# Square sums on TensorE, tables during the first loads and low halves on VectorE in an eight-core encoder block

## The chip, the cores and the metric

One Trainium2 chip, all eight cores. Each core computes 256 of the 2048 output positions; nothing is exchanged between cores. The time is that of the slowest core on the device, in microseconds (us). A profile shows one execution on its slowest core, here core 2.

## The reference

One layer over x (1 x 2048 x 1024, float32), then a last RMSNorm:

```
mod = silu(c) @ w_ada + b_ada -> sh1, sc1, gt1, sh2, sc2, gt2
h = rms(x, g_mix) * (1 + sc1) + sh1
u, p = split(h @ w_in)                      # 512 + 512 channels
y = gelu(S5 scan of u: 32 groups of 16 channels, 64 complex states)
y_ssm = (y @ w_glu + b)[val] * sigmoid(gate)
y_pool = (window means 2/4/8/16 of p, minus p) @ w_pool, scaled
x = x + gt1 * concat(y_ssm, y_pool) @ w_out
h = rms(x, g_ffn) * (1 + sc2) + sh2
v, g = split(h @ w_up); g = causal conv of width 3
x = x + gt2 * ((silu(g) * v) @ w_down)
out = rms(x, g_fin)
```

## The kernel before, in words

P = 128 partitions, KD = 8 blocks of 128 channels. Every float32 product is three fp32r matmuls: high and low half of the weight by high and low half of the data (`three`, L1297). A high half is a rounding copy on ScalarE, a low half the difference of raw and high on another engine.

The first half of the program computes u for the 2048 positions up to the core's last (it needs them for the state at the start of its own 256), in 16 tiles of 128 positions (NTILE = 16). For tile n: SP loads x_raw (`load_x`, L330; two buffers, freed by `x_lo`), ScalarE casts x_h (`x_high`, L436), VectorE makes x_l (`x_low`, L892), TensorE runs 24 matmuls of 512 columns (`u_tile`, L1350) into bank n % 6, and VectorE writes `u_out(n)` (L920): bank times the position's 1/rms plus a bias row. The norm's scale is applied behind the matmul: a1 = (1 + sc1) * g_mix is folded into the weights wu_h and wu_l, 1/rms comes per position from `stat`, in three windows of tiles, 0 to 3, 4 to 7 and 8 to 15 (`window_start` L911, a root on ScalarE, `window_end` L916). The sums of squares come from ScalarE's `squares(n)` (L442): it squares a second copy of the tile, x_row, which has positions on the partitions, with an accumulated sum for each, and then issues the load of x_row n + 2 on its own queue. The 16 loads of x_row have 512 KB each.

a1 comes from `scale_sums` (L886, VectorE): eight 512 KB pieces of w_ada, each multiplied by a broadcast silu(c) and summed along the row. The shift sh1 comes from column matmuls on TensorE (`shift_sums`), where 4 quadrants of 32 output rows run beside each other, and is turned into columns by `part_cols` (L1313). `u_bias` (L1377) multiplies the shift with wu as 8 full matmuls, `own_norm` (L1384) sums the squares of the core's own 280 positions as 8 full matmuls.

Between the tiles VectorE computes the tables of powers of the SSM's decay (`prep_steps`, `prep_angles`, `prep_powers`, `prep_tables`, `first_weights`, `all_weights`, `base_levels`), and, in the last tiles, 16 rounds of powers (`powers_parts`, `powers_sum`), which TensorE transposes (`flip_powers`, in ROUNDS of tiles 11 to 15) and ScalarE copies to `e` (`e_copy`). `in_step` makes the input maps from b_in. `pool_in` (L1390), 96 matmuls of 280 columns for the pool branch, stands behind tile 10 and swaps two banks that ScalarE's `pool_out` empties. The order of every engine's work is written out by hand; VectorE's is in L1043 to L1110, with the dictionary `behind` for the rounds, ScalarE's in the loop `for n in range(NTILE)` (L536), SP's queue in L353 to L390. An engine works in order, so that a wait of one instruction holds everything behind it.

After the tiles come the state matmuls (L1438), the state by chunks, the y of the S5, GLU, pooling, the output projection, the second norm and the feed-forward network (NF = 22 blocks). Their weights come as 82 units of 512 KB through a ring of four buffers (`load_unit`, `unit_high` L463). The low half of units 0 to 3 and of units from `unit_d(0)` = 20 on is VectorE's (`unit_low`, L988); of units 4 to 19 it is GpSimd's (L706), and so are the low halves of the mixed channels (`mix_low`, L781). GpSimd also makes half of the output map `cl` from c_in and the pooling sums.

Of the kernel before, what the change touches and what calls it, by code (L numbers as in the profile page):

```python
# [24 lines left out]
P = 128  # L25
# [98 lines left out]
def build(nc, I):  # L124
# [27 lines left out]
    tbase, tbase2 = (at(n, 6 + 4 * i, [P, G, BASE]) for i, n in enumerate(("tbase", "tbase2")))  # L152
    lc, ls = (at(n, 15 + 2.375 * i, [P, NM, G]) for i, n in enumerate(("lc", "ls")))
# [7 lines left out]
    def col(name, i=0, n=1):  # L161
# [8 lines left out]
    xr = [at(f"x_row{i}", 93.25 + 4 * i, [P, D]) for i in range(2)]  # L170
# [4 lines left out]
    csl = at("c_silu", 135.25, [P, D])  # L175
# [10 lines left out]
    tbase_tmp = [at(f"tbase_tmp{i}", o, [P, G, BASE // 2]) for i, o in enumerate((137.3125, 148.25))]  # L186
# [69 lines left out]
    x_hi, x_lo, u_mm, u_ev, bias_mm, sq_row, root_in, root = (sem(n) for n in (  # L256
        "x_hi", "x_lo", "u_mm", "u_ev", "bias_mm", "sq_row", "root_in", "root"))
    own_sqr, own_raw, own_mm, own_full, hp_hi, hp_lo, p_mm, p_ev, pt_ready = (sem(n) for n in (
        "own_sqr", "own_raw", "own_mm", "own_full", "hp_hi", "hp_lo", "p_mm", "p_ev", "pt_ready"))
    ring_hi, ring_lo_p, ring_lo_d = (sem(n) for n in ("ring_hi", "ring_lo_p", "ring_lo_d"))  # L260
# [33 lines left out]
    ROUNDS = {11: range(0, 3), 12: range(3, 6), 13: range(6, 9), 14: range(9, 12), 15: range(12, 16)}  # L294
# [24 lines left out]
    def _(sp):  # L319
        sp.dma_start(cols[:], I["cols"]).then_inc(ld_cols, 16)  # L320
        sp.dma_start(csl[:], I["c"].to_broadcast([P, D])).then_inc(ld_csl[0], 16)

        def load_ada(i):

            if i >= NADA:
                sp.wait_ge(ada_sc, i - NADA + 1)
            src = I["w_ada"][0, i] if i < KD else I["w_adr"][0, i - KD]
# [12 lines left out]
        def load_mac(n):  # L340
# [8 lines left out]
            src = I["w_ada"][1, n - 3 * KD] if n >= 3 * KD else I["w_adr"][1 + n // KD, n % KD]  # L349
# [20 lines left out]
        sp.dma_start(xo[:], I["xo"]).then_inc(ld_xo, 16)  # L370
        load_x(6)

        sp.wait_ge(ada_sc, KD)
# [10 lines left out]
        load_x(12)  # L384
        for i in range(2):
            sp.dma_start(c_in[i][:], I["ssm"][:, 2 + i]).then_inc(ld_c, 16)
        for n in range(13, NTILE):
            load_x(n)

        sp.wait_ge(it_ready, CH)  # L390
        for part in range(2):
            gs = slice(part * G // 2, (part + 1) * G // 2)
            sp.wait_ge(*((u_mm, NTILE) if part else (x_lo, NTILE)))
            for i in range(2):
# [23 lines left out]
        sp.dma_start(csl2[:], I["c"].to_broadcast([P, D])).then_inc(ld_csl[1], 16)  # L418
# [16 lines left out]
    def _(act):  # L435
# [22 lines left out]
        def own_squares():  # L458
            act.wait_ge(ld_xo, 16)
            act.wait_ge(ada_sh, KD)  # L460
            A.activation(own_sq[:], xo[:], ACT.Square).then_inc(own_sqr, 1)
# [17 lines left out]
        act.wait_ge(ld_csl[0], 16)  # L479
# [1256 lines left out]
```

## Time and profile before

| | us |
|---|---|
| median of 3 runs (544.61 to 550.6) | 548.12 |
| the profiled execution | 549.4 |
| its span, first to last instruction, core 2 | 547.7 |
| spans of the eight cores | 536.6 to 547.7 |
| TensorE busy in the span | 465.0 |
| VectorE busy | 353.0 |
| ScalarE busy | 215.5 |
| GpSimd busy | 84.6 |

PE is TensorE, PEld its weight loads, DVE VectorE, ACT ScalarE, POOL GpSimd, SP SyncE, which issues nearly all loads. A float32 matmul that isn't fp32r stands as two records. A matmul's duration overlaps that of the next; the distance of two starts is its price. In square brackets stands the idle time of the engine before an instruction, and who ended it.

### The profile page before, as it was taken

Reading aid. Unit: us, or ns where it says so; the run is one execution under the profiler, and the core shown is the slowest. Engines: PE = TensorE matmul, PEld = TensorE weight load, DVE = VectorE, ACT = ScalarE, POOL = GpSimd, SP = SyncE. Lnnn points to the kernel's source line nnn. Section 1 sums busy time; section 2 is a strip of 40 time slices with the busy share of each in tenths; the row PEclk is TensorE's granted clock in tenths of the full one; section 3 lists DMA queues with packets and bytes.
Section 4 is the critical chain, followed back from the end, with each engine's and each line's share of the span. In section 5 each row is a group of like instructions: output and inputs, shape, how many; then the busy total and the mean of one; then the engine's idle time right before and its main releaser. Section 6 shows DMA issues by size and latency. Waiting matters only on the chain.

```text
span 547.7 us, 9507 instructions; the slowest of 8 cores (536.6 to 547.7 us)
## 1 busy us (share of the span) xinstructions
PE 465.0 (85%) x3176; PEld 405.4 (74%) x3176; DVE 353.0 (64%) x738; ACT 215.5 (39%) x340; POOL 84.6 (15%) x85
## 2 busy tenths in 40 slices
PE   0099996794798998869898993899999999999994
PEld 0077675584676896248766792899999999999993
DVE  2688854894999588763310116678788776676753
ACT  1234528833233205002741334443444434444343
POOL 2000000000000498500843562000000000000000
PEclk9999999897888888758687997899999999999995
DMA  7999894483011407734949632067676665665402
GB/s 237 319 287 294 266 270 153 115 205 147 35 39 38 117 1 207 246 60 118 357 129 344 244 121 100 1 238 274 224 264 232 231 192 166 190 197 180 156 1 77
DMA packets 31023, 96.83 MB, mean 177 GB/s; under 512 B 7104, under 2 KB 8256, under 8 KB 30464
## 3 DMA queue, kind: packets, MB, share of 16 engines
q1 hardware_dynamic: 28384, 88.36, 50.6%
q10 hardware_dynamic: 2592, 7.87, 4.7%
q8 instruction: 26, 0.43, 0.3%
q14 instruction: 21, 0.17, 0.1%
HBM read 91.89 MB, written 1.05 MB: 170 GB/s over the span
## 4 chain that ended last, share of the span: by engine, by line
PE 53%; DVE 15%; DMA 13%; issue 7%; SPq 5%; ACT 5%; DVEq 1%; ACTq 0%
PE bank L1639 12%; PE bank L1299 10%; PE bank L1300 10%; PE bank L1301 10%; DMA x_row<-xr 5%; DMA mod_raw<-w_adr 4%; SPq L410 4%; DMA wu_raw<-wu 3%; PE bank L1438 3%; PE bank L1309 2%; ACT x_row L445 1%; DVE t_tmp L980 1%; DVE t_buf L985 1%; DVE scratch L823 1%; DVE t_buf L977 1%
## 5 line engine op out<-in xcount | busy, mean ns | idle before, releaser
L467 ACT CAST w_h<-w_raw 128x1024 fp32r<-128x1024 f32 x82 | 84.6, 1048 | 65.8 <-PE bank L1301 48.9
L1299 PE MATMUL bank<-h_h,w_h 128*128 128x258 f32 (+1 forms) x352 | 100.5, 285 | 8.2 <-DVE h_l L1243 8.2
L1301 PE MATMUL bank<-h_h,w_l 128*128 128x258 f32 (+1 forms) x352 | 100.2, 285 | 0.0
L1300 PE MATMUL bank<-h_l,w_h 128*128 128x258 f32 (+1 forms) x352 | 100.1, 284 | 0.0
L992 DVE TENSOR_TENSOR w_l<-w_raw,w_h 128x1024 fp32r<-128x1024 f32 x66 | 79.6, 1221 | 18.4 <-ACT w_h L467 18.4
L1299 PEld LDWEIGHTS bank<-h_h,w_h 128*128 128x128 f32 x352 | 67.9, 193 | 8.6 <-issue 8.6
L1300 PEld LDWEIGHTS bank<-h_l,w_h 128*128 128x128 f32 x352 | 68.0, 193 | 0.0
L1301 PEld LDWEIGHTS bank<-h_h,w_l 128*128 128x128 f32 x352 | 67.6, 192 | 0.0
L1367 PE MATMUL bank<-wu_h,x_h 128*128 128x512 f32 x120 | 51.5, 430 | 5.6 <-ACT x_h L440 5.6
L1639 PE MATMUL bank<-hid_h,w_h 128*128 128x256 f32 x176 | 49.8, 283 | 2.4 <-DVE w_l L992 2.4
L1639 PE MATMUL bank<-hid_h,w_l 128*128 128x256 f32 x176 | 49.8, 283 | 0.0
L1639 PE MATMUL bank<-hid_l,w_h 128*128 128x256 f32 x176 | 49.8, 283 | 0.0
L1368 PE MATMUL bank<-wu_l,x_h 128*128 128x512 f32 x120 | 49.5, 413 | 0.0
L709 POOL TENSOR_TENSOR w_l<-w_raw,w_h 128x1024 fp32r<-128x1024 f32 x16 | 37.9, 2375 | 44.1 <-ACT w_h L467 44.0
L1639 PEld LDWEIGHTS bank<-hid_h,w_h 128*128 128x128 f32 x176 | 33.7, 191 | 2.6 <-issue 2.6
L1367 PEld LDWEIGHTS bank<-wu_h,x_h 128*128 128x128 f32 x120 | 24.3, 203 | 13.2 <-issue 8.7
L1372 PE MATMUL bank<-wu_h,x_l 128*128 128x512 f32 x120 | 32.8, 410 | 1.5 <-DVE x_l L894 1.5
L1639 PEld LDWEIGHTS bank<-hid_h,w_l 128*128 128x128 f32 x176 | 33.7, 192 | 0.0
L1639 PEld LDWEIGHTS bank<-hid_l,w_h 128*128 128x128 f32 x176 | 33.7, 191 | 0.0
L726 POOL TENSOR_TENSOR cl<-c_in,x 128x512 f32<-128x512 f32 x4 | 4.2, 1055 | 181.1 <-PE bank L1410 181.1
L1372 PEld LDWEIGHTS bank<-wu_h,x_l 128*128 128x128 f32 x120 | 23.1, 198 | 6.6 <-issue 2.3
L1368 PEld LDWEIGHTS bank<-wu_l,x_h 128*128 128x128 f32 x120 | 24.4, 203 | 4.8 <-issue 0.2
(303 smaller groups left out, 915.3 us busy)
## 6 DMA issues: line engine op xcount, KB each, us to landing
w_raw<-units SPq DMA_DIRECT2D x82, 512.0 KB, 4.8
mod_raw<-w_adr SPq DMA_DIRECT2D x24, 512.0 KB, 9.3
x_raw<-xu SPq DMA_DIRECT2D x16, 512.0 KB, 7.5
x_row<-xr ACTq DMA_DIRECT2D x14, 512.0 KB, 6.6
ada<-w_ada SPq DMA_DIRECT2D x8, 512.0 KB, 10.8
ada<-w_adr SPq DMA_DIRECT2D x8, 512.0 KB, 9.2
mod_raw<-w_ada SPq DMA_DIRECT2D x8, 512.0 KB, 5.3
x_own<-xo SPq DMA_DIRECT2D x2, 1120.0 KB, 12.0
```

Of the source, the lines that this page charges most:

```text
L410: sp.dma_start(tm[s * H:(s + 1) * H, gs, s * H:], kern[rows, :, 0:P - s * H]).then_inc(ld_tm[q], 16)
L467: A.copy(wh[u % NH][:], raw[u % NR][:]).then_inc(ring_hi, 1)
L709: TT(wl[u % NH][:], raw[u % NR][:], wh[u % NH][:].bitcast(F32), ALU.subtract).then_inc(ring_lo_p, 1)
L992: TT(wl[u % NH][:], raw[u % NR][:], wh[u % NH][:].bitcast(F32), ALU.subtract).then_inc(ring_lo_d, 1)
L1299: T.matmul(out, sh, mh, start=first, stop=False)
L1300: T.matmul(out, sh, ml, start=False, stop=False)
L1301: return T.matmul(out, sl, mh, start=False, stop=last)
L1367: T.matmul(ps[n % 6][:], xh[n % 2][:, k], wuh[:, k], start=k == 0, stop=False)
L1368: T.matmul(ps[n % 6][:], xh[n % 2][:, k], wul[:, k], start=False, stop=False)
L1372: last = T.matmul(ps[n % 6][:], xl[n % 2][:, k], wuh[:, k], start=False, stop=k == KD - 1)
L1438: last = T.matmul(ps[r % 4][:, g % 4 * P:(g % 4 + 1) * P], ee[:, h, g, :], us[:, h, g, :], start=h == 0, stop=h == 1)
L1639: last = T.matmul(o, s[u % NH][:, ks], m[j % 2][:], start=j == 0 and k % 2 == 0 and n == 0, stop=j == NF - 1 and n == 2, skip_group_check= ...
```

## The change

1. The scale sums go to TensorE (`scale_sums`, `scale_columns`); the broadcast load of c and its Silu go.
2. The loads of x_row go. ScalarE squares x_raw in two halves (`sq_x`), TensorE adds them over the channels with 8 matmuls of 32 output rows (`sum_rows`), ScalarE copies the row sums out (`rows_out`), and one matmul with one column turns them into a column (`sum_column`). Both stand inside `u_tile`. The windows become five.
3. VectorE begins with the tables, and `scale_in`, `weights_low` and `x_low(1)` stand between the steps of its exponential; `in_step` and the bases come ahead of the rounds. Tiles 10 to 15 hold the flips, `pool_in` stands behind tile 9, with banks U_BANK.
4. The bias and the own norm are summed in four quadrants and spread by one matmul each; ScalarE copies between.
5. SP's queue: `load_x(n)` waits for `sq_hi` too, x 9 and up are behind b_in, c_in is behind the last square sums.
6. All low halves of the ring and `mix_low` go to VectorE.

```diff
-        if u < U_GLU:
-            return ring_lo_d, u + 1
-        return (ring_lo_d, U_GLU + u + 1 - U_DVE) if u >= U_DVE else (ring_lo_p, u + 1 - U_GLU)
+        return ring_lo, u + 1
-    ROUNDS = {11: range(0, 3), 12: range(3, 6), 13: range(6, 9), 14: range(9, 12), 15: range(12, 16)}
+    ROUNDS = {10: range(0, 2), 11: range(2, 4), 12: range(4, 7), 13: range(7, 10), 14: range(10, 13), 15: range(13, 16)}
+    U_BANK = (0, 1, 2, 3, 4, 6) + tuple((n - 6) % 5 for n in range(6, NTILE))
+    SUM_BANK, SCALE_BANK = 5, 6
+    WINDOW = ((0, 4), (4, 8), (8, 12), (12, 14), (14, 16))
...
 SP:
         def load_x(n):
             if n >= 2:
                 sp.wait_ge(x_lo, n - 1)
+                sp.wait_ge(sq_hi, 2 * n - 2)
...
-        load_x(7)
-        for u in range(U_GLU):
+        for u in range(2):
+            load_unit(u)
+        load_x(7)
+        for u in range(2, U_GLU):
             load_unit(u)
-        for n in range(8, 12):
-            load_x(n)
+        load_x(8)
         sp.wait_ge(own_full, KD)
         for i in range(2):
             sp.dma_start(b_in[i][:], I["ssm"][:, i]).then_inc(ld_b, 16)
-        load_x(12)
+        for n in range(9, NTILE):
+            load_x(n)
+        sp.wait_ge(sq_mm, 2 * NTILE)
         for i in range(2):
             sp.dma_start(c_in[i][:], I["ssm"][:, 2 + i]).then_inc(ld_c, 16)
-        for n in range(13, NTILE):
-            load_x(n)
...
 ScalarE:
         def squares(n):
-            act.wait_ge(ld_xr[n % 2], 16 * (n // 2 + 1))
-            A.activation(xr[n % 2][:], xr[n % 2][:], ACT.Square, accum_out=stat[:, 0, n:n + 1]).then_inc(sq_row, 1)
-            if n + 2 < NTILE:
-                act.wait_ge(sq_row, n + 1)
-                A.dma_start(xr[n % 2][:], I["xr"][:, n + 2, :]).then_inc(ld_xr[n % 2], 16)
+            for h in range(2):
+                if n:
+                    act.wait_ge(sq_mm, 2 * n + h - 1)
+                A.activation(sq_x[h][:], xraw[n % 2][:, KD // 2 * h:KD // 2 * (h + 1)], ACT.Square).then_inc(sq_hi, 1)
+        def rows_out(n):
+            act.wait_ge(sq_mm, 2 * n + 2)
...
+            A.copy(sum_row[n % 2][:, 0:P + n], ps[SUM_BANK][:, 0:P + n]).then_inc(sq_ev, 1)
...
+        for n in range(2, NTILE):
+            x_high(n)
+            if n == 5:
+                window_root(0)
+                part_columns(0)
+            if n == 7:
+                half_root(orow[3][:], orow[2][:], OWN_ROOT)
...
+            squares(n)
+            if n == 4:
+                part_rows(0)
+            if n == 5:
+                bias_row()
+            if n == 6:
+                own_rows()
+            if n == 10:
+                for m in range(4):
+                    pool_out(m)
+            for r in ROUNDS.get(n - 1, ()):
+                e_copy(r)
+            rows_out(n)
+            if n == 4:
+                power_tables()
+                weight_tables()
+            if n == 5:
+                bias_out()
+                own_squares()
+            if n == 7:
+                unit_high(0)
+                unit_high(1)
+                own_scaled(range(4))
+            if n == 8:
+                own_high(0)
+                own_scaled(range(4, KD))
+                own_high(1)
+                unit_high(2)
+                unit_high(3)
...
 VectorE:
+        prep_steps()
+        dve.wait_ge(consts, 2)
+        TT(pick[:], ident[:, 0:P:4 * H], ident[:, 2 * H:P:4 * H], ALU.add).then_inc(pick_ready, 1)
+        prep_angles()
+        prep_powers([nothing] * 8 + [scale_in, nothing, weights_low, lambda: x_low(1)])
+        x_low(2)
+        prep_tables()
+        first_weights()
+        x_low(3)
+        all_weights()
+        base_start()
+        base_levels(range(0, 2))
+        x_low(4)
+        window_start(0, 4)
+        base_levels(range(2, 4))
+        x_low(5)
+        window_end(0, 4, 1)
+        base_levels(range(4, 5))
+        dve.wait_ge(bias_ready, 1)
+        for n in range(4):
+            u_out(n)
+        x_low(6)
+        own_start()
+        own_end()
+        x_low(7)
+        own_normed()
+        unit_low(0)
+        unit_low(1)
+        own_low(0)
+        x_low(8)
+        unit_low(2)
+        unit_low(3)
+        own_low(1)
+        window_start(4, 8)
+        dve.wait_ge(tab_ready, 2)
+        dve.wait_ge(ld_b, 32)
+        in_step(0)
+        in_step(1)
+        window_end(4, 8, 3)
+        u_out(4)
+        u_out(5)
         x_low(9)
...
+        behind = {1: [(x_low, 11)], 3: [(x_low, 12)], 5: [(window_start, 8, 12)], 6: [(window_end, 8, 12, 4), (u_out, 8), (x_low, 13)],
+                  7: [(u_out, 9)], 8: [(u_out, 10)], 9: [(x_low, 14), (u_out, 11)], 11: [(window_start, 12, 14)],
+                  12: [(window_end, 12, 14, 5), (x_low, 15), (u_out, 12)], 13: [(u_out, 13)]}
...
+        for t in range(KS):
+            unit_low(U_GLU + t)
...
         for t in range(KS):
+            if t:
+                unit_low(U_OUT + t - 1)
             dve.wait_ge(sig_r, t + 1)
...
+            mix_low(t, 5 + t)
...
 TensorE:
+        def sum_rows(n):
+            for h in range(2):
+                pe.wait_ge(sq_hi, 2 * n + h + 1)
+                if n and h == 0:
+                    pe.wait_ge(sq_ev, n)
+                for q in range(4):
+                    last = T.matmul(ps[SUM_BANK][32 * q:32 * (q + 1), 0:P], ones[:, 0:32], sq_x[h][:, q], start=h == 0, stop=h == 1,
+                                    skip_group_check=True)
+                last.then_inc(sq_mm, 1)
...
+        scale_sums()
+        scale_columns()
+        pe.wait_ge(a1_ready, 1)
+        sum_rows(0)
         first_tile()
+        sum_column(0)
         for n in range(1, NTILE):
+            between = {2: [(sum_rows, n)], 6: [(sum_column, n)]}
+            if n == 4:
+                between[4] = [(shift_columns,)]
+            if n == 5:
+                between[3], between[KD + 2] = [(bias_rows,)], [(bias_spread,)]
+            if n == 6:
+                between[4] = [(own_spread,)]
+            u_tile(n, between)
...
             if n == 5:
                 own_norm()
-            if n == 10:
+            if n == 9:
                 pool_in()
```

## Rows read from the trace of the kernel before

**Rows 1.** Stages, core 2: PE, PEld, DVE, ACT, POOL busy; PEclk, DMA share, GB/s
```profile
36.00:84.00 48.00, 48.00 (x217) 34.27 (x215) 34.06 (x74) 18.51 (x26) 0.00 (x0) 1.00 0.91 278
...
138.50:186.90 48.40, 41.08 (x186) 33.00 (x185) 44.22 (x78) 16.65 (x36) 0.93 (x1) 0.81 0.15 37
...
256.00:303.00 47.00, 41.38 (x268) 33.44 (x267) 6.23 (x12) 20.21 (x35) 24.27 (x16) 0.75 0.77 267
```

**Rows 2.** TensorE's timeline, 41 to 76 us, and the two-column matmuls
```profile
41.92 0.39 PE L1367 MATMUL bank<-wu_h,x_h 128*128 128x512 f32 x1
...
47.45 1.92 PE L1309 MATMUL bank<-ada,c_columns 128*32 128x512 f32 x16
...
64.47 7.03 PE L1381 MATMUL bank<-wu_raw,b 128*128 128x512 f32 x16
...
75.91 3.93 PE L1387 MATMUL bank<-own_sq,ones 128*128 128x280 f32 x16
...
L1320 PE MATMUL bank<-pick,part_row x32: 251/262/352, 58.0 to 319.0; 128*128 128x2 f32 x32
```

**Rows 3.** ScalarE's timeline, the square sums at 121 and 129 us
```profile
120.97 1.06 ACT L445 ACTIVATE x_row<-x_row 128x1024 f32<-128x1024 f32 x1 [3.41 <-DMA x_row<-xr]
...
129.15 1.06 ACT L445 ACTIVATE x_row<-x_row 128x1024 f32<-128x1024 f32 x1 [1.63 <-DMA x_row<-xr]
```

**Rows 4.** TensorE's timeline, pool_in to the first state matmul
```profile
116.95 0.29 PE L1299 MATMUL bank<-hp_h,w_h 128*128 128x280 f32 x1
...
123.00 0.29 PE L1301 MATMUL bank<-hp_h,w_l 128*128 128x280 f32 x1
130.72 0.57 PE L1299 MATMUL bank<-hp_h,w_h 128*128 128x280 f32 x1 [7.43 <-ACT pt L514]
...
168.49 0.43 PE L1368 MATMUL bank<-wu_l,x_h 128*128 128x512 f32 x1
168.75 0.43 PE L1367 MATMUL bank<-wu_h,x_h 128*128 128x512 f32 x1
...
186.90 3.32 PE L1438 MATMUL bank<-u,e 128*128 128x128 f32 x23 [1.08 <-ACT e L475]
```

**Rows 5.** A stage of core 5, TensorE alone
```profile
160.00:187.00 27.00, 21.45 (x114) 1.00 0.22 50
```

**Rows 6.** The start: load of cols, timeline of VectorE and ScalarE, the chain
```profile
cols<-cols SPq DMA_DIRECT2D x1, 198.5 KB, 2.8
...
25.18 5.14 ACT L487 ACTIVATE wu_h<-wu_raw,a 128x512 fp32r<-128x512 f32 x8 [1.84 <-DMA wu_raw<-wu]
...
26.02 5.39 DVE L905 SCALAR_TENSOR_TENSOR wu_l<-wu_raw,a,wu_h 128x512 fp32r<-128x512 f32 x8 [1.28 <-ACT wu_h L487]
...
32.64 0.17 DVE L851 COPY y<-cols 128x32 f32<-128x32 f32 x1
...
56.73 0.80 DVE scratch L823
```

**Rows 7.** VectorE and ScalarE, single operations; b_in's loads, us to landing
```profile
104.34 2.15 ACT L506 ACTIVATE own_f<-own_f,b,a 128x280 f32<-128x280 f32 x4
...
139.56 0.68 DVE L1012 TENSOR_TENSOR it<-it,it_tmp 128x512 f32<-128x512 f32 x1
...
b_in<-ssm SPq DMA_DIRECT2D x2, 256.0 KB, 10.2
...
99.93 1.22 DVE L894 TENSOR_TENSOR x_l<-x_raw,x_h 128x1024 fp32r<-128x1024 f32 x1
...
148.52 1.40 DVE L924 SCALAR_TENSOR_TENSOR u<-bank,stat,u_bias 128x512 f32<-128x512 f32 x2
```

**Rows 8.** Low halves on GpSimd (costliest groups), TensorE at 290 us
```profile
L709 POOL TENSOR_TENSOR w_l<-w_raw,w_h 128x1024 fp32r<-128x1024 f32 x16 | 37.9, 2375 | 44.1 <-ACT w_h L467 44.0
...
290.66 1.79 PE L1309 MATMUL bank<-mod_raw,c_columns 128*32 128x512 f32 x4 [2.25 <-DMA mod_raw<-w_adr]
```

**Rows 9.** TensorE alone, the stage behind the gap at 131 us
```profile
131.00:134.00 3.00, 3.00 (x14) 0.52 0.00 0
```

More of the change, by code:

```diff
@@ L460, in own_squares, with own_rows, bias_row, bias_out @@
             act.wait_ge(ada_sh, KD)
-            A.activation(own_sq[:], xo[:], ACT.Square).then_inc(own_sqr, 1)
+            A.activation(own_sq[:], xo1[:], ACT.Square).then_inc(own_sqr, 1)
+        def own_rows():
+            act.wait_ge(own_mm, 1)
+            A.copy(orow[3][:], ps[7][:, 0:PT]).then_inc(own_ev, 1)
+        def bias_row():
+            act.wait_ge(bias_mm, 1)
+            A.copy(part_row[0][:], ps[7][:]).then_inc(bias_ev, 1)
+        def bias_out():
+            act.wait_ge(bias_mm, 2)
+            A.mul(bias[:], ps[7][:], 1.0 / 32).then_inc(bias_ready, 1)
         def unit_high(u):
@@ L487, in _ @@
             A.activation(wuh[:, k], wraw[:, k], ACT.Identity, scale=a1[:, k:k + 1]).then_inc(wu_hi, 1)
+        rows_out(0)
         x_high(1)
+        squares(1)
+        rows_out(1)
         def part_rows(i):
@@ L1077, in _ @@
         u_out(7)
-        own_low(0)
-        unit_low(0)
+        for i in range(2, 5):
+            in_step(i)
         x_low(10)
-        unit_low(1)
-        own_low(1)
-        unit_low(2)
-        unit_low(3)
-        x_low(11)
-        base_levels(range(4, 5))
-        window_start(8, 16)
+        for i in range(5, CH):
+            in_step(i)
         for t in tb:
@@ L1107, in _ @@
             parts = ahead
-            for work, n in behind.get(r, ()):
-                work(n)
+            for work, *n in behind.get(r, ()):
+                work(*n)
         def rotations(lev, tmp):
@@ L1122, in rotations @@
             L(TT(es[:, :, dst], es[:, :, dst], t2, ALU.add))
-        u_out(NTILE - 1)
+        window_start(14, 16)
+        window_end(14, 16, 6)
+        u_out(14)
+        u_out(15)
         dve.wait_ge(it_ready, CH)
@@ L1223, in _ @@
             TS(mixf[w][:], ps[Y_BANK[4 + w]][:, 0:MT], col("b_pool", w), col("pool_scale", w), ALU.add, ALU.mult).then_inc(mix_f, 1)
+        for w in range(4):
+            mix_low(4 + w, w + 1)
         for t in range(KS):
+            if t:
+                unit_low(U_OUT + t - 1)
             dve.wait_ge(sig_r, t + 1)
@@ L1348, in first_tile, with u_tile @@
             last.then_inc(u_mm, 1)
-        def u_tile(n, between=None):
+        def u_tile(n, between):
             rounds = list(ROUNDS.get(n, ()))
@@ L1360, in u_tile @@
             if n >= 6:
-                pe.wait_ge(u_ev, n - 5)
+                pe.wait_ge(u_ev, n - 5 if n <= 10 else n - 4)
+            o = ps[U_BANK[n]][:]
             for k in range(KD):
-                if between and k == 2:
-                    between()
                 if n == 1:
                     pe.wait_ge(wu_lo, k + 1)
-                T.matmul(ps[n % 6][:], xh[n % 2][:, k], wuh[:, k], start=k == 0, stop=False)
-                T.matmul(ps[n % 6][:], xh[n % 2][:, k], wul[:, k], start=False, stop=False)
+                T.matmul(o, xh[n % 2][:, k], wuh[:, k], start=k == 0, stop=False)
+                T.matmul(o, xh[n % 2][:, k], wul[:, k], start=False, stop=False)
+                for work, *a in between.get(k, ()):
+                    work(*a)
                 flips(k)
```

275 lines of the change are left out of this document (121 added, 154 removed).

## The prediction

> **What bounds the kernel now.** I read in this order: the stages, TensorE's timeline with what ended its idle time, the square sums on ScalarE, and VectorE's first 60 us. The 16 u-tiles run from 26 to 186.9 us. Up to 84 us TensorE is full at granted clock 1.00 [rows 1]; one tile of 24 matmuls takes 5.5 us (41.92 to 47.45, [rows 2]). Then come two kinds of loss. First, from 123 to 131 us TensorE does next to nothing [rows 4]. The square sums of x need a second copy of x by rows; ScalarE's last three wait for those loads (3.4 us before one at 120.97, 1.6 us before the last at 129.15, [rows 3]), `pool_out(0)` stands behind them in ScalarE's order, and TensorE waits 7.4 us for it at 130.72 [rows 4]. VectorE's `window_start(8, 16)` waits for the same sums, and every round of powers stands behind that. Second, from 138.5 to 186.9 us VectorE is 44.2 of 48.4 us busy while TensorE has 7.3 us to spare at clock 0.81 [rows 1]: VectorE bounds this stretch. What it ends with is the first state matmul at 186.90, released by the last `e` copy [rows 4]. Core 5, at clock 1.00 in this stretch, has 21.5 of 27 us busy in 160 to 187 [rows 5]: a faster TensorE gains nothing there now.
>
> **Part 1, the start.** `scale_sums` goes from eight VectorE sums with a broadcast c (its 512 KB load goes too) to 8 pairs of column matmuls on an idle TensorE. A block of 8 such matmuls takes 1.9 us as a whole [rows 2], of which only the last two follow the last load. What a1 then waits for is VectorE's own order: the tables now start when `cols` has landed (1.1 + 2.8 = 3.9 us, [rows 6]), and `scale_in` stands behind the ninth step of the exponential. Now that way, from 32.64 (L851) to 56.73 (L823, the tenth step), is 24.1 us with three `x_low` of 1.2 us in it, so 20.4 us [rows 6]. a1 at 3.9 + 20.4 + 0.2 = 24.5 us; the high parts of wu start now at 25.18, behind their load [rows 6]. So 0.7 us at most are won. The low parts of wu (5.4 us, [rows 6]) start 3 us behind that and end at 33.1; TensorE takes them last, from about 34. Value: tile 0 ends 0.5 us earlier, bounds 0 and 0.7. The 20 us of tables no longer lie among the tiles, but VectorE had slack there (34.1 of 48 us busy in 36 to 84, [rows 1]), so this pays only later.
>
> **Part 2, the squares.** Gone are 8 MB of loads by rows with their 14 issues on ScalarE's queue, and the stall at 123 to 131. Added in each tile: two half-tile Squares (as much as the one of before, without its accumulator read), a copy out, 8 matmuls of 32 output rows and 128 columns, and one of a single column. The trace shows no such matmul at 128 columns. 8 at 512 take 1.9 us [rows 2], a quarter is 0.5; a matmul with 2 columns takes 0.26 us [rows 2]. Bounds for the sum: 0.5 (all beside others) and 2.2 us (no cheaper at 128 columns). I take 0.8 us, near the scaled rows, as the width is what differs: +12.8 us of TensorE over 16 tiles. Back come the bias (7.0 us, [rows 2]) for a quartered sum and one spread, 1.9 + 0.9, and the own norm (3.9 us, [rows 2]) for 1.0 + 0.5: -6.6 us.
>
> A new order: `x_high(n)` stands on ScalarE behind `rows_out(n-1)`, so behind the sums at k = 2 of tile n-1, some 1.9 us into it; with copy and cast it is ready at 3.3 us, and the tile lasts 6.3. Hidden, with 3 us to spare.
>
> **Part 3, the timetable.** Tiles of 5.5 + 0.8 us from 36.0. Tile 4 starts at 59 (two shift sums of 1.9 us before it). Tile 5 (66) holds the bias and spread and waits 1 us for squares that stand behind a root with its table load: it ends at 76.2. `own_norm` waits for the own squares, now behind `bias_out`, until 77.8; tile 6 starts at 78.9, 7 at 85.8. `x_high(8)` stands behind four `own_scaled` (2.2 us, [rows 7]), which wait for VectorE: tile 8 at 93.8, and it loses 1.2 us to `x_low(8)`, which stands behind `own_low(0)`.
> Then the new queue: on SP the loads of x 9 and up stand behind both `b_in`, which wait for `own_full`. That comes in ScalarE's stage 8, behind rows_out, own_high and own_scaled, at 99.2; 1 MB at the 278 GB/s of [rows 1] with 2 us of latency lands at 105. Tile 9 starts at 106, 4.8 us late. VectorE has `in_step` 0 and 1 (8 operations of 0.6, [rows 7]) and a window before `x_low(9)`, which ends at 113.9; tile 9 ends at 115.8. Queued behind the waiting VectorE are u_out 4 and 5 and x_low(9) only. The channel product `pool_in` follows without the wait for ScalarE: half of it is 6.2 us (116.95 to 123.00, [rows 4]), so 12.3, and 1 us for a clock that fell in the gap: 129.1. Before, it ended at 138.5 but with one tile more done.
> Left are 6 tiles and 16 flips. At clock 0.81 a matmul takes 0.26 us (168.49 to 168.75, [rows 4]), so 24 are 6.3; sums 1.0; a flip 0.53 (3.7 us lie between the starts of two flips with 12 matmuls of 0.264 between them). 6 x 7.3 + 16 x 0.53 = 52.3 us: 181.4, and 1.1 us for the last `e` copy: 182.5. VectorE has from 115.3 on three in_steps (5.4), 16 rounds (26), 6 x_low (1.2 each, [rows 7]), three windows (4.5), ten u_out of 0.7 [rows 7] and 1.1 of small ones: 51 us, which with waits for flips in tiles 10 and 11 ends at some 176. So TensorE is late last. 186.9 - 182.5 = 4.4 us gained.
>
> First what the row says of the clock: TensorE was full from 36 to 84 us at 1.00 on core 2, and fell to 0.81 only by 138.5 [rows 1]; core 5 had 1.00 in 160 to 187 [rows 5]. The Trainium skill (TensorE: Matmul & The Clock Gate, section "Seeing it yourself") says that a peak-current limiter takes a whole die to 13/16 of the clock while several of its cores are dense with matmuls. The first 48 us disagree; by that rule the change, which makes TensorE denser, would put all tiles at 0.81, and the time would be that of rival C.
>
> **Part 4, low halves.** 16 `w_l` of 2.38 us on GpSimd [rows 8] become 16 of 1.2 us on VectorE, which is 6.2 of 47 us busy there [rows 1]. TensorE waits in this stretch for `mod_raw` loads (2.3 us at 290.66, [rows 8]), whose issue hangs on TensorE's own sums, and for no low half. Worth 0; the cost if cover were gone is 0.7 us, where `unit_low` stands ahead of a mix step, and TensorE has 2 us of other work there. Bounds -1 and +1. The load of c_in, now behind the last square sums (172 of 181), lands before GpSimd takes it at the last flip: 0. From the state matmuls on all else hangs on their end and moves with it.
>
> **Sum.** The profiled execution took 549.4 us (span 547.7): 549.4 - 4.4 = 545.0. The median of the runs is 548.1, 1.3 below it, so 543.7; I say 543.5.
>
> **Rivals.** B, a bigger gain: TensorE keeps clock 1.00 behind `pool_in`, or the waits at tiles 8 and 9 come out smaller. At 1.00 six tiles and the flips take 6 x 6.3 + 16 x 0.45 = 45 us, then VectorE (176) sets the end: 177, gain 10, 538. For it: core 5 [rows 5]. Against it: the slowest core counts, and it had 0.81. Chance 0.24.
> C, no change: the clock falls to 0.81 from tile 1 on, as now by 138.5; tiles 1 to 7 then take 1.1 us more each, 7.5 us, less some slack at tiles 5 and 6, so 4 to 7.5 on 543.7: 548 to 551. For it: TensorE has less idle time than now. Against it: 48 full us at 1.00 [rows 1]. Chance 0.12.
> D, slower: the queue at tile 9. If `b_in` and x 9 take 10.2 us to land [rows 7] in place of 5, tile 9 starts 5 us later; after 10 us of idle its 24 matmuls run at half clock (1.2 GHz, +5.5; 0.52 was granted behind the gap of 7.4 us, [rows 9]) and the first of pool_in too (+1.5). 12 us lost against 4.4 gained, less 2 us that VectorE uses: 548.1 + 5.6 = 553.7. It decides when tile 9 starts after 110. For it: each such load now takes 5 to 10 us. Against it: at 94 to 104 us nothing else is on the queues once the rows are gone. Chance 0.14.
> E, the change does not do what it says: a column sum costs the upper bound of 2.2 us, +1.4 x 6 = 8.4 behind pool_in alone: 552. Chance 0.03.
>
> **Numbers.** The forecast has 0.47, by itself 540 to 547. Faster than 1% (under 542.6; 1% is about what a measurement of this kernel can tell): 0.21 of the forecast, 0.24 of B, 0.01 of C: 0.46. Slower: 0.14 of D, 0.01 each of C and E: 0.16. Within 1%: 0.38. The range takes in B and most of D: 534 to 553.
>
> **What would show it.** Right: no TensorE wait at 123 to 131; the first tile end at 36; column sums of 0.7 to 1.0 us a tile; a gap of 3 to 6 us ahead of tile 9 released by ScalarE's cast behind the x load; TensorE without idle from pool_in to the state matmuls, which start at 181 to 184; the stretch behind them as long as before (360.8 us). Wrong: state matmuls after 187 or before 179, x 9 landing past 110, TensorE waiting for `w_l` or `mix_l` in the output projection, or VectorE still setting the pace at tiles 12 to 15.

## The result, and the profile after

The changed kernel takes 542.92 us, median of nine runs (541.97 to 581.44), against 548.12 us before. The ratio is 0.9897, with a 95% interval of 0.987 to 0.9924: faster by 1.0%. In some executions of any of these kernels the cores of one die get a lower clock and the time is some per cent longer (562.94 and 581.44 us above are two of them), and the ratios here leave those out. The profiled execution took 542.67 us, with a span of 541.1 us on core 0.

The spans and mean clocks of four of the eight cores, after:

```profile
core 0: 541.1 us, clock 0.933
...
core 3: 528.9 us, clock 0.954
...
core 6: 528.0 us, clock 0.954
core 7: 534.5 us, clock 0.945
```

Before, the spans lay between 536.6 and 547.7 us with clocks of 0.900 to 0.945. In this pair of executions the median of each die fell by about 10 us (545.0 to 534.4 and 542.5 to 532.8) and the slowest core by 6.6. Over all counted runs on one chip (the second set below) the two are alike: the mean span of all cores fell by 5.6 us (540.9 to 535.3), that of the slowest core by 6.2 (547.2 to 541.0). The first state matmul starts at 185.1 to 188.9 us on the eight cores before (mean 186.9) and at 178.8 to 181.5 after (mean 180.2).

The stages of core 0 after, with the columns of [rows 1]: stretch, its length, busy time of TensorE, its weight loads, VectorE, ScalarE and GpSimd, granted TensorE clock, DMA share, GB/s.

```profile
36.00:84.00 48.00, 45.95 (x317) 30.77 (x316) 27.28 (x73) 21.40 (x38) 0.00 (x0) 1.00 0.54 176
84.00:117.00 33.00, 22.82 (x121) 16.08 (x121) 23.62 (x32) 17.76 (x29) 0.00 (x0) 0.84 0.19 48
117.00:131.00 14.00, 14.00 (x100) 13.44 (x99) 13.60 (x25) 2.08 (x5) 0.00 (x0) 1.00 0.28 78
131.00:180.00 49.00, 48.38 (x331) 38.15 (x330) 38.42 (x78) 25.29 (x58) 0.00 (x0) 1.00 0.20 53
...
256.00:303.00 47.00, 40.76 (x270) 30.81 (x269) 21.00 (x32) 19.32 (x34) 0.00 (x0) 0.85 0.77 253
```

Four readings. The first 48 us are full at clock 1.00, as in [rows 1], with half of the DMA traffic (0.54 against 0.91). In 84 to 117 us TensorE now idles for 10 of 33 us. The hole at 123 to 131 us [rows 4] is gone. From 131 to 180 us TensorE is busy for 48.4 of 49 us and has clock 1.00; the stretch up to the state matmuls before had 0.81 [rows 1].

TensorE's timeline after, from tile 8 to the first state matmul (start and length in us; idle time before it and its releaser in brackets):

```profile
95.31 0.47 PE L1424 MATMUL bank<-wu_h,x_h 128*128 128x512 f32 x1 [2.46 <-ACT x_h L444]
...
102.64 2.06 PE L1431 MATMUL bank<-wu_h,x_l 128*128 128x512 f32 x8 [0.88 <-DVE x_l L901]
...
111.54 0.76 PE L1424 MATMUL bank<-wu_h,x_h 128*128 128x512 f32 x1 [6.84 <-ACT x_h L444]
...
132.62 0.29 PE L1320 MATMUL bank<-hp_h,w_l 128*128 128x280 f32 x1
...
180.87 9.39 PE L1522 MATMUL bank<-u,e 128*128 128x128 f32 x82 [1.49 <-DVE u L927]
```

Tile 8 starts 2.5 us late and waits again for its low half. Tile 9 starts at 111.5 after 6.8 us of idle. `pool_in` then runs without a wait up to 132.9, and the state matmuls start at 180.87 (186.90 before, [rows 4]). What releases them now is VectorE's last `u_out`, not ScalarE's `e` copy.

Who kept tile 9 waiting: SyncE's queue, with x 9 issued behind the two `b_in` loads, 0.95 us after their start, and ScalarE's cast behind the landing.

```profile
102.07 0.80 SPq L385 DMA_DIRECT2D b_in<-ssm  x2
103.02 53.93 SPq L335 DMA_DIRECT2D x_raw<-xu  x7
```

```profile
110.24 1.05 ACT L444 CAST x_h<-x_raw 128x1024 fp32r<-128x1024 f32 x1 [5.14 <-DMA x_raw<-xu]
```

The squares' matmuls on TensorE: the eight column sums of a tile in two halves, the single-column matmul, and the own norm.

```profile
36.27 0.65 PE L1371 MATMUL bank<-sq_x,ones 128*32 128x128 f32 x16
...
42.76 0.64 PE L1371 MATMUL bank<-sq_x,ones 128*32 128x128 f32 x16
...
45.31 0.28 PE L1378 MATMUL bank<-ones,sum_row 128*128 128x1 f32 x2
...
77.99 1.15 PE L1455 MATMUL bank<-own_sq,ones 128*32 128x280 f32 x16 [1.74 <-ACT own_sq L482]
```

### The profile page after: what moved, and what is told of

It reads as the page before. It is cut to its first block, busy times and chain, and to the rows that moved or that the text cites. A ratio compares the mean times of both kernels' runs of the same rounds, so it can differ in the third digit from the quotient of the medians.

```text
span 541.1 us, 10309 instructions; the slowest of 8 cores (528.0 to 541.1 us)
## 1 busy us (share of the span) xinstructions
PE 471.3 (87%) x3510; PEld 401.0 (74%) x3510; DVE 369.8 (68%) x755; ACT 219.3 (41%) x363; POOL 41.4 (8%) x61
## 4 chain that ended last, share of the span: by engine, by line
PE 69%; DVE 12%; DMA 5%; issue 5%; SPq 4%; ACT 4%; DVEq 1%; ACTq 0%
PE bank L1723 12%; PE bank L1318 10%; PE bank L1319 10%; PE bank L1320 10%; PE bank L1424 5%; PE bank L1425 4%; SPq L414 4%; PE bank L1431 3%; PE bank L1522 3%; PE bank L1328 2%; DMA mod_raw<-w_adr 2%; PE bank L1371 2%; DMA x_raw<-xu 1%; PE bank L1483 1%; DMA w_raw<-units 1%
## 5 line engine op out<-in xcount | busy, mean ns | idle before, releaser
L992 DVE TENSOR_TENSOR w_l<-w_raw,w_h 128x1024 fp32r<-128x1024 f32 x82 | 99.2, 1222 | 39.6 <-ACT w_h L500 30.1
L1424 PE MATMUL bank<-wu_h,x_h 128*128 128x512 f32 x120 | 53.5, 446 | 9.3 <-ACT x_h L444 9.3
L1431 PEld LDWEIGHTS bank<-wu_h,x_l 128*128 128x128 f32 x120 | 22.0, 188 | 6.1 <-issue 1.8
L1328 PE MATMUL bank<-mod_raw,c_columns 128*32 128x512 f32 x96 | 18.6, 661 | 8.3 <-DMA mod_raw<-w_adr 8.3
L901 DVE TENSOR_TENSOR x_l<-x_raw,x_h 128x1024 fp32r<-128x1024 f32 x16 | 19.6, 1224 | 9.1 <-ACT x_h L444 8.3
## 6 DMA issues: line engine op xcount, KB each, us to landing
mod_raw<-w_adr SPq DMA_DIRECT2D x24, 512.0 KB, 10.5
```

Source lines behind the costliest of these rows:

```text
L901: TT(xl[n % 2][:], xraw[n % 2][:], xh[n % 2][:].bitcast(F32), ALU.subtract).then_inc(x_lo, 1)
L992: TT(wl[u % NH][:], raw[u % NR][:], wh[u % NH][:].bitcast(F32), ALU.subtract).then_inc(ring_lo, 1)
L1328: last = T.matmul(ps[PART_BANK[i]][32 * q:32 * (q + 1), :], csc[:, k:k + 1].to_broadcast([P, 32]), t[:, 512 * h:512 * (h + 1)], start=k < ...
L1424: T.matmul(o, xh[n % 2][:, k], wuh[:, k], start=k == 0, stop=False)
L1431: last = T.matmul(o, xl[n % 2][:, k], wuh[:, k], start=False, stop=k == KD - 1)
```

## The experiments

Twelve runs in three sets, each set on one chip beside its own runs of the kernel before: e1, e2, e3, e5 (before 550.88 us), then the changed kernel again, e6, e7, e4 (548.91), then e6 again, e8, e9, e10 (547.46). Ratios are against the kernel before of the same set, and a small difference between ratios of two sets says little. "State start" is the start of the first state matmul over the cores of the profiled execution. The kernel before got different clocks in the three sets and hardly another time: its slowest core had 0.898, 0.937 and 0.935 in the mean over the counted runs, whose medians were 550.9, 548.4 and 547.5 us.

**The changed kernel again**, the base of the second set.

> The changed kernel as it is, on the chip of this set, so that the next three can be set beside it: 0.987 to 0.992 of the kernel before, state matmuls at 179 to 182 us on all cores, clock 1.00 from 131 to 180.

Measured: 0.9887 [0.9866, 0.9908], median 542.44 us, state start 180.6 to 181.9. The 6.9 us of idle ahead of tile 9 are there again. So the size of the effect and its main wait repeat on another chip. In this set the slowest core has the same clock with both kernels (means 0.937 before and 0.935 changed), so the gain is not one of the clock.

**e5: the kernel before, without its row loads.** ScalarE squares the first tile over and over, in place of the rows that it would have loaded.

```diff
-            act.wait_ge(ld_xr[n % 2], 16 * (n // 2 + 1))
-            A.activation(xr[n % 2][:], xr[n % 2][:], ACT.Square, accum_out=stat[:, 0, n:n + 1]).then_inc(sq_row, 1)
-            if n + 2 < NTILE:
-                act.wait_ge(sq_row, n + 1)
-                A.dma_start(xr[n % 2][:], I["xr"][:, n + 2, :]).then_inc(ld_xr[n % 2], 16)
+            if n == 0:
+                act.wait_ge(ld_xr[0], 16)
+                act.wait_ge(ld_xr[1], 16)
+            else:
+                act.wait_ge(sq_row, n)
+            A.activation(xr[1][:], xr[0][:], ACT.Square, accum_out=stat[:, 0, n:n + 1]).then_inc(sq_row, 1)
```

> The kernel before, its 14 later loads of x_row left out: every square sum reads the first row tile again, so the 1/rms of most positions is that of others. It prices the row loads alone. Theory: ScalarE no longer waits for rows at 121 to 129, pool_out(0) comes at about 124, TensorE does not stand 7.4 us, VectorE's rounds start 6 to 7 us earlier, and as VectorE bounds that stretch the state matmuls start at 179 to 182: 5 to 8 us faster than before, 0.985 to 0.991. Rival: VectorE's own work ahead of the rounds sets their start, and 2 us or less come out. On the clock: if the higher clock of the changed kernel behind pool_in comes from TensorE not having stood before it, this one has 1.00 in 131 to 180 too; if it comes from the smaller traffic of loads or another order of work, it keeps 0.81.

Measured: 0.9658 [0.9602, 0.9713], median 531.32 us, state start 167.6 to 170.2. That is some 18 us earlier than before in the mean over the cores (169.0 against 186.9), far more than expected. In 84 to 117 us TensorE has no idle time at all, with the same matmuls per tile as before (core 4):

```profile
84.00:117.00 33.00, 33.00 (x184) 29.09 (x183) 30.36 (x62) 22.44 (x36) 0.00 (x0) 1.00 0.32 96
```

So the row loads cost the kernel before some 18 us, not the 8 us of the hole at 123 to 131 alone. The change takes these loads away too and shows only 6 to 7 us; the rest, some 11 us, goes back into what else it does. The next experiments look for those.

The two accounts of the clock in the expectation both failed: with the hole gone, six cores had 0.90 to 0.95 in 131 to 167 us, the stretch up to the first state matmul, and cores 4 and 5 of the same execution had 0.80. Cores 4 and 0:

```profile
131.00:167.00 36.00, 32.50 (x145) 26.49 (x146) 34.22 (x58) 12.87 (x27) 0.00 (x0) 0.80 0.18 45
```

```profile
131.00:167.00 36.00, 31.21 (x152) 24.55 (x151) 34.09 (x58) 14.11 (x31) 0.34 (x1) 0.94 0.18 45
```

Their state starts, 169.7 and 170.2 us on cores 4 and 5, lie within 2.6 us of the earliest and within 0.5 of the latest of the others (167.6 to 169.7). In the order before, a lower clock of TensorE costs next to nothing here, as the prediction says.

**e2: the column sums twice.** The eight column matmuls of each tile are done a second time into other columns of the bank.

```diff
                 for q in range(4):
+                    T.matmul(ps[SUM_BANK][32 * q:32 * (q + 1), 2 * P:3 * P], ones[:, 0:32], sq_x[h][:, q], start=h == 0, stop=h == 1,
+                             skip_group_check=True)
+                for q in range(4):
                     last = T.matmul(ps[SUM_BANK][32 * q:32 * (q + 1), 0:P], ones[:, 0:32], sq_x[h][:, q], start=h == 0, stop=h == 1,
                                     skip_group_check=True)
```

> The changed kernel with each tile's 8 column matmuls of squares run twice (the second copy goes to unused columns of the bank). The profile shows 0.65 us for one block at full clock. Theory, TensorE bounds the stretch behind pool_in: 6 tiles times 0.6 us, so the state matmuls start 3.5 to 4.5 us later, and tiles 1 to 7 shift too, hidden in part by the wait for x 9: in all +4 to +7 us, 0.997 to 1.003 of the kernel before. Rival, VectorE is the bound there: under 1.5 us. Rival on the clock, more TensorE work brings the clock down from 1.00 in 131 to 180: it would be 0.81 there and the state matmuls start 10 us or more later.

Measured: 0.9911 [0.9876, 0.9946], median 546.28 us, state start 184.1 to 186.1: 4.7 us later than with single sums on core 0, 4.2 to 5.1 in the means over the cores against the two profiles of the changed kernel. The ratio alone doesn't tell the two kernels apart. More work on TensorE does reach the end, and there the last `e` copy, the end of TensorE's chain of flips, releases the state matmuls:

```profile
185.55 1.69 PE L1525 MATMUL bank<-u,e 128*128 128x128 f32 x13 [1.08 <-ACT e L508]
```

**e7: three quarters of the column sums left out.**

```diff
                     last = T.matmul(ps[SUM_BANK][32 * q:32 * (q + 1), 0:P], ones[:, 0:32], sq_x[h][:, q], start=h == 0, stop=h == 1,
-                                    skip_group_check=True)
+                                    skip_group_check=True) if n == 0 or q == 0 else last
```

> The changed kernel with 6 of the 8 column matmuls of squares left out in tiles 1 to 15 (the 1/rms of most positions is wrong, the order of work and all waits stay). Twice the matmuls put the state matmuls 4.7 us later. Theory, they stand on TensorE's path everywhere: three quarters of 0.65 us less a tile, 0.45 x 15 = 7 us at most; the part of tiles 1 to 8 is lost where tile 9 waits for x 9 only if that load does not move with them, but own_full moves with TensorE, so 4 to 6 us come out. Rival, VectorE stands right behind TensorE in tiles 10 to 15: then under 2 us.

Measured: 0.9913 [0.9884, 0.9942], median 544.24 us, state start 180.0 to 182.2. Less work on TensorE gives nothing. With e2 this says that two engines arrive together. The stages of the changed kernel show the second one, VectorE (core 0):

```profile
131.00:157.00 26.00, 26.00 (x175) 20.56 (x174) 17.29 (x34) 13.08 (x28) 0.00 (x0) 1.00 0.14 42
157.00:177.00 20.00, 20.00 (x144) 15.77 (x143) 19.12 (x38) 10.62 (x25) 0.00 (x0) 1.00 0.15 34
```

Up to 157 us VectorE has slack and waits for TensorE's flips and tiles; in the last 20 us it is busy for 19.1. TensorE's own column reads full throughout, but in e7 it has a fifth fewer matmuls in the same time (160 to 170 us, core 0; first e7, then the changed kernel):

```profile
160.00:170.00 10.00, 10.00 (x56) 8.00 (x55) 9.61 (x19) 5.68 (x15) 0.00 (x0) 1.00 0.02 7
```

```profile
160.00:170.00 10.00, 10.00 (x68) 7.98 (x68) 9.61 (x19) 5.72 (x14) 0.00 (x0) 1.00 0.00 1
```

(56 against 68 records for the same 9.61 us of VectorE.) The releaser of the state matmuls is again VectorE's last `u_out`, on all eight cores. A full column of TensorE in a stage is thus no proof that TensorE sets the pace there.

**e1: x 9 ahead of the wait.** The load of x 9 goes ahead of SyncE's wait for `own_full`.

```diff
         load_x(8)
+        load_x(9)
 
         sp.wait_ge(own_full, KD)
...
-        for n in range(9, NTILE):
+        for n in range(10, NTILE):
             load_x(n)
```

> The changed kernel with the load of x 9 issued before SP waits for own_full. Theory: tile 9 starts 10 us late (111.5 against 101.6 at the earliest) only because this load stands behind own_full and both b_in; freed, tile 9 starts at 104 to 106, but x_low(9) still stands behind in_step 0 and 1, which wait for b_in (they start at 108.2), so tile 9 ends at some 117 in place of 120, TensorE is the bound behind it, and the state matmuls start 2 to 4 us earlier: 0.994 to 0.997 of the changed kernel. Rival: VectorE sets the end at about 176 to 180 anyway, so the state matmuls stay within 1 us of 180.9 and the time is the same.

Measured: 0.9835 [0.9786, 0.9883] from two runs only, so the ratio decides little. On the six cores of the profile that had clock 1.00 the state start is 181.0 to 182.4, no gain. Tile 9 does start early (core 0), but then waits for its low half, which stands behind `in_step` 0 and 1 on VectorE:

```profile
106.92 0.47 PE L1425 MATMUL bank<-wu_h,x_h 128*128 128x512 f32 x1 [1.58 <-ACT x_h L445]
...
117.47 3.75 PE L1432 MATMUL bank<-wu_h,x_l 128*128 128x512 f32 x8 [3.99 <-DVE x_l L902]
```

One wait had covered another. The rival's number came, by this wait at tile 9 and not, as the rival had it, by VectorE's work behind it. In the same execution core 5 had clock 1.00 and core 7 had 0.81 in 131 to 180 us; the state matmuls began at 181.8 and 188.1.

```profile
131.00:180.00 49.00, 49.00 (x338) 39.05 (x337) 37.79 (x76) 25.06 (x57) 0.00 (x0) 1.00 0.18 49
```

```profile
131.00:180.00 49.00, 49.00 (x304) 39.37 (x303) 34.34 (x66) 22.61 (x49) 0.00 (x0) 0.81 0.12 33
```

Between these two cores, with the same program, 6.3 us go with the clock. Core 7 from the end of `pool_in` to the state matmuls:

```profile
133.54 0.31 PE L1321 MATMUL bank<-hp_h,w_l 128*128 128x280 f32 x1
...
188.09 1.19 PE L1523 MATMUL bank<-u,e 128*128 128x128 f32 x7 [1.08 <-ACT e L509]
```

That is 54.2 us (133.85 to 188.09), with the `e` copy as the releaser. The same stretch takes 47.9 us on core 5 (133.9 to 181.8).

**e6: x 9 early and its low half ahead of the steps**, that is e1 and

```diff
         window_start(4, 8)
+        x_low(9)
...
         u_out(5)
-        x_low(9)
```

> The changed kernel with both links of the queue at tile 9 taken away: the load of x 9 ahead of SP's wait for own_full, and x_low(9) ahead of in_step 0 and 1 on VectorE. With the first alone, tile 9 started at 106.9 in place of 111.5 but stood 4.0 us for x_low(9) and ended no earlier. Theory: now it ends at 113 in place of 120, pool_in and all behind it move, TensorE stays full, and the state matmuls start 4 to 7 us earlier; the whole is 3 to 6 us shorter than the changed kernel. Rival: VectorE, with in_steps now later, sets the pace of tiles 10 to 15, and less than 2 us come out.

Measured: 0.9848 [0.9821, 0.9874], state start 176.1 to 179.1, 3 us ahead of the changed kernel on the same chip. The counted runs were at 539.8 to 541.5 us against 542.4. That is less than the theory's 4 to 7 us and more than the rival's 2: the wait was worth 3.

**e6 again**, the base of the third set.

> The same kernel as e6_x9_and_low9, as the base of the three others of this set. All theories: ratio 0.982 to 0.988, state matmuls at 176 to 179 us.

Measured: 0.9858 [0.9833, 0.9882], median 538.99 us, state start 175.9 to 179.0.

**e8: e6 without the wait at tile 8.**

```diff
-                own_scaled(range(4))
...
             squares(n)
+            if n == 8:
+                own_scaled(range(4))
...
-        own_low(0)
         x_low(8)
+        own_low(0)
```

> e6 with the wait at tile 8 taken away too: x_high(8) and its squares stand ahead of the four own_scaled on ScalarE, x_low(8) ahead of own_low(0) on VectorE. Theory P (TensorE has been without slack ever since the waits at tiles 8 and 9, so that each microsecond of them reaches the state matmuls): the 2.5 us at 94.96 and the wait for x_low(8) go, state matmuls at 173 to 176, ratio 0.976 to 0.983 against the kernel before. Theory V (VectorE, with its 16 rounds and low halves, is just as late as TensorE by the last tiles): tile 8 starts 2.5 us earlier, but the state matmuls stay at 176 to 179 and the ratio within 0.2% of e6_again.

Measured: 0.9808 [0.9782, 0.9834], state start 173.3 to 177.0. Its mean over the cores is 175.0 against 177.4 in e6 again, so 2.4 us come through, as theory P has it. On core 0 both waits of tile 8 are gone (2.5 us for `x_h` and 1.5 for `x_l` in e6 again), while the one ahead of tile 9 grew from 1.6 to 3.3. Core 0 in 84 to 117 us, first e6 again, then e8:

```profile
84.00:117.00 33.00, 23.93 (x137) 17.12 (x136) 23.16 (x33) 18.62 (x30) 0.00 (x0) 0.95 0.21 64
```

```profile
84.00:117.00 33.00, 27.25 (x154) 20.94 (x153) 27.31 (x38) 18.54 (x30) 0.00 (x0) 0.90 0.21 65
```

Not only TensorE has 3.3 us more done by 117 us, VectorE has 4.2 more. That is why this helps where thinner sums don't: it brings both engines forward. This is the fastest version that leaves nothing out, 1.9% under the kernel before where the changed kernel is 1.1% under it in its own set.

**e9: thin sums on e6**, the edit of e7.

> e6 with 6 of the 8 column matmuls of tiles 1 to 15 left out (the sums are then over a quarter of the rows). TensorE has some 0.4 us a tile less to do. Theory P: 6 tiles behind pool_in and the ones ahead of it give 3 to 5 us, state matmuls at 172 to 175. Theory V: state matmuls at 176 to 179 as in e6_again, and VectorE's u_out or a flip is what ends TensorE's waits in tiles 12 to 15.

Measured: 0.9845 [0.9822, 0.9868], state start 175.7 to 178.2, a mean of 176.9 against 177.4. Theory P fails here for TensorE alone, theory V holds: with the waits at tile 9 gone, the sums are still covered. P's "TensorE without slack" must read "TensorE and VectorE both without slack".

**e3: low halves back on GpSimd** (part 4 of the prediction undone in the changed kernel), and **e4: part 4 alone** in the kernel before.

```diff
+        def unit_low(u):
+            pool.wait_ge(ring_hi, u + 1)
+            pool.wait_ge(*used(u - NH))
+            TT(wl[u % NH][:], raw[u % NR][:], wh[u % NH][:].bitcast(F32), ALU.subtract).then_inc(ring_lo_p, 1)
...
-        for t in range(KS):
-            unit_low(U_GLU + t)
...
-            unit_low(U_OUT + 4 + m)
```

(The diff is of e3, cut to the units; the mix halves move in the same way. That of e4 is its reverse on the kernel before.)

> The changed kernel with the low halves of units 4 to 19 and of the mixed channels back on GpSimd. Theory: worth nothing, within 1 us of the changed kernel, since TensorE waits there for mod_raw loads. Rival: they were worth some us, as buffers come free 1.2 us earlier each; then this is 2 us or more slower than the changed kernel.

> The kernel before with the low halves of units 4 to 19 and of the mixed channels on VectorE, and nothing else of the change. Theory: 0 to 1 us, no difference that can be measured (0.997 to 1.002). Rival: 2 us or more faster.

Measured: e3 0.9875 [0.9818, 0.9932], e4 0.9995 [0.9975, 1.0016]. By e4 part 4 is worth nothing, to within 0.25%. e3 agrees, but it rests on three runs (539.3 to 542.8 us) and could hide 3 us either way.

**e10: smaller `mod_raw` loads on e6.**

```diff
-            sp.dma_start(mraw[i][:], src).then_inc(ld_mac[i], 16)
+            if 8 <= n < 3 * KD:
+                sp.dma_start(mraw[i][:, 0:D // 4], src[:, 0:D // 4]).then_inc(ld_mac[i], 16)
+            else:
+                sp.dma_start(mraw[i][:], src).then_inc(ld_mac[i], 16)
```

> e6 with the 16 mod_raw loads of the GLU and output stages (number 8 to 23) cut to a quarter of their size, 2 MB in place of 8 MB (the sums of three of the modulation vectors are then taken over stale data in part). Theory M (the cores lose time unevenly in 250 to 320 us because these loads wait on each other and TensorE waits for them): TensorE's waits for mod_raw vanish on every core, the spread of the spans falls from 12 to 14 us to under 6 us, and the slowest core ends 5 to 9 us earlier, ratio 0.968 to 0.976. Rival N (the waits for mod_raw only stand where another load, a w_raw unit or the clock, would bind next): the spread stays over 9 us and the ratio within 0.4% of e6_again.

Measured: 0.972 [0.9698, 0.9743], median 531.72 us: 1.4% under e6 again, 7.5 us, inside theory M's forecast. On core 7, the slowest of e6 again, whose span falls by 8.8 us (537.5 to 528.7), the waits for these loads fall from 5.5 to 1.5 us (groups of TensorE's lines, 250 to 330 us: busy and mean ns, idle before; first e6 again, then e10):

```profile
L1329 PE MATMUL bank<-mod_raw,c_columns 128*32 128x512 f32 x64 | 13.2, 629 | 5.5 <-DMA mod_raw<-w_adr 5.5
```

```profile
L1332 PE MATMUL bank<-mod_raw,c_columns 128*32 128x512 f32 x64 | 9.1, 602 | 1.5 <-DMA mod_raw<-w_adr 1.5
```

The spread of the spans falls from 12.4 to 8.4 us only, so M missed that number (under 6), though the rival's (over 9) isn't met either. Nor do the waits vanish: from 190 to 420 us they are still 1.2 to 4.3 us a core, against 4.1 to 8.1 in e6 again. The edit also takes 6 MB off the traffic of this stretch (DMA share on core 7 in 250 to 320 us: 0.72 in e6 again, 0.52 in e10), so that the 7.5 us may be the price of the traffic as a whole; the waits that the trace names fell by 4.0 us of core 7's 8.8. What keeps the cores 8 us apart stays open.

## Why the prediction came out right, and where two of its steps did not

The time was 542.9 against 543.5 forecast, the profiled execution 542.67 against 545.0. That closeness is partly luck: two steps missed by about 4 and 5 us, with opposite signs.

**Start.** ScalarE's high parts of wu, which wait for a1, began at 24.8 where 24.5 was forecast, and tiles 1 to 7 went nearly at the forecast pace (tile 8 at 95.3, forecast 93.8). Right.

**Price of the sums.** 0.64 and 0.28 us, 0.92 a tile by the modelled lengths, and 1.0 by the distance of the sums of tiles 1 and 2 (36.27 to 42.76, 6.5 us, against 5.5 for a tile before); 0.8 was taken. Rival E's 2.2 is out. But e7 and e9 showed that taking most of it away changes nothing, while e2 showed that as much again costs 4.7 us: the added sums just fill the slack that VectorE leaves.

**Tile 9, missed.** The prediction put x 9's landing at 105 and tile 9 at 106. The wait for `own_full` ended 3 us later than forecast (`b_in` issued at 102.07 against 99.2), and x 9 was issued another 0.95 us behind. The cast, which waited for x 9, started at 110.24, 7 us after the issue where 6 had been allowed. Tile 9 came at 111.5. That is past rival D's own threshold of 110, but not for D's reason: D had `b_in` and x 9 land in 10.2 us, where `b_in` took 5.2 (median) and x 9 about 7, and most of the delay is that of `own_full`. The price was also smaller than D's: the engine had idled for 6.8 us, not 10, and the clock was at half (1.2 GHz) only for the first part of the tile.

```profile
111.50:114.00 2.50, 2.46 (x6) 1.82 (x6) 2.19 (x7) 0.94 (x2) 0.00 (x0) 0.50 0.00 0
111.50:120.00 8.50, 8.46 (x41) 6.29 (x42) 8.01 (x16) 3.21 (x6) 0.00 (x0) 0.70 0.23 61
```

At 0.70 over 8.5 us that is 2.6 us (8.5 x 0.30) of lost full-speed time, where D had 5.5 and 1.5. `pool_in` ended at 132.9 in place of 129.1.

**The clock behind `pool_in`, missed.** The prediction took 0.81, from [rows 1]. It was 1.00 on all eight cores in 131 to 180 us, here and in the profile of the same kernel on another chip. From the end of `pool_in` to the state start took 48.0 us instead of 53.4 (52.3 and 1.1). This is rival B's condition, and it paid back the 3.8 us of tile 9 and 1.6 more. The forecast's own price of the stretch was good: on core 7 of e1, at 0.81, it took 54.2 us, and the `e` copy came last. But with `pool_in` ending at 132.9, as it did, 54.2 us would have put the state matmuls at 187.1 (an estimate from these two rows), and nothing would have been gained against 186.9. The higher clock stood in the prediction only as rival B, at 0.24; this is the luck in it. What made the clock hold isn't shown: TensorE was denser than before (48.4 of 49 us), not less dense, and e4, with the same stages as the kernel before up to the state matmuls, had 0.87 to 0.93 in 131 to 175 us on another chip, and was no faster for it (state start 184.1 to 189.0). So the kernel before does not always have 0.81 there either. The Trainium skill (TensorE: Matmul & The Clock Gate, section "Seeing it yourself") has a peak-current limiter that takes a whole die to 13/16 when several of its cores are dense; here eight dense cores ran at 1.00, so the trace disagrees with that rule. By it, the stretch would have been the 53.4 us of the forecast. Rival C, which rested on it, did not happen.

**What is late last, missed in name.** The prediction had VectorE done at 176, and TensorE late last with the `e` copy. VectorE's last `u_out`, which ended at 180.6, was the releaser (state matmuls at 180.87); the last `e` copy had ended at 180.3. VectorE had begun later than forecast, since `x_low(9)` started at 115.50 where its end had been put at 113.9:

```profile
100.03 1.33 DVE L944 TENSOR_TENSOR hp_l<-own_f,hp_h 128x1120 fp32r<-128x1120 f32 x1 [5.90 <-ACT hp_h L555]
...
115.50 1.22 DVE L901 TENSOR_TENSOR x_l<-x_raw,x_h 128x1024 fp32r<-128x1024 f32 x1
```

The sum, 182.5, came within 1.6 us of the measured 180.9 all the same, because the two engines end within a microsecond of each other.

**Behind the state matmuls.** The stretch was forecast to stay at 360.8 us; it was 360.2 (541.1 less 180.9). Part 4 at 0 is confirmed by e4, and e3 doesn't speak against it. TensorE's wait for `mod_raw` loads, which the prediction had named and costed as unchanged, is longer after: from 190 to 420 us it is 4.1 to 8.3 us on the eight cores (8.3 on the slowest), where it was 1.5 to 7.8 before. Such a load takes 10.5 us to land on core 0 (7.6 before) and 9.6 on core 2 (9.3 before). e10 shows that on e6 three quarters of 16 of these loads are worth 7.5 us; why the waits grew with the change isn't shown.

**The reading of the kernel before.** The largest error stands outside the sum. The prediction saw the cost of the row loads as one hole of 8 us behind which VectorE bound anyway. e5 puts it at about 18 us. About 11 of them are lost again in the changed kernel. By experiment, 3 of these are the order at tile 9 (e6), 2.4 the order at tile 8 (e8), none the column sums alone (e7, e9); some 6 stay unaccounted for. A part of them may be `in_step` and table work that stands elsewhere in VectorE's order now, but that wasn't tried.

## What to carry to other kernels

When a change puts loads behind a wait in a queue, work out that wait's time from every engine it hangs on and ask what else stands in the same queue: here one 512 KB load behind another engine's finish made tile 9 late, and moving it alone gained nothing until the low half behind it was moved too. Test a bound from both sides, by doubling the work and by leaving it out; where only doubling tells, two engines arrive together, and only an edit that brings both forward pays. Before costing a removed load at the one stall it shows, take it out of the kernel before and time that. And a change that uses up an engine's slack makes its clock count: at 0.8 the order before lost next to nothing (e5), the new one 6 us (e1).

## What was not expected of the hardware

In the first pair of profiles TensorE's granted clock was higher with the changed kernel, though the engine was busier: 1.00 in 131 to 180 us with 48.4 of 49 us busy, where before core 0 had 0.77 with 44.4 of 49 busy:

```profile
131.00:180.00 49.00, 44.35 (x205) 37.50 (x205) 47.98 (x87) 15.09 (x32) 0.00 (x0) 0.77 0.17 41
```

That the change raised it isn't shown: over whole spans the slowest core of the kernel before had 0.90 in the first set and 0.94 in the other two, where the changed kernel had 0.94 as well. A level of 0.81 can hold for cores 6 and 7 alone while core 5 of the same die has 1.00 (e1). And cores running the same program end 11.5 and 13.1 us apart in the two profiles of the changed kernel: they are 1 to 3 us apart at the first state matmul, 5 to 9 at the first matmul of the GLU (about 260 us), 11 to 13 at the first of the output projection (about 285 us), and stay so to the end.

The same idle time doesn't bring the same clock on every core either. In e6 again each core stands 2.5 us ahead of tile 8, behind a stretch at 1.00. Then cores 0, 5 and 7 had 0.50 to 0.55 in the next 3 us, and the other five had 1.00. Cores 5 and 1, which start the tile at 95.1 us both:

```profile
95.00:97.60 2.60, 2.52 (x6) 1.65 (x6) 0.00 (x0) 0.87 (x2) 0.00 (x0) 0.55 0.00 0
```

```profile
95.00:97.60 2.60, 2.50 (x24) 1.77 (x25) 0.00 (x0) 1.04 (x3) 0.00 (x0) 1.00 0.00 0
```
